# Gated-delta pairs of a hybrid encoder trunk: the first two slots of the output projection move inside the inversion, one place later each

**Trace summary.** The page is one execution under the profiler, slowest core; times in us unless marked ns, Lnnn a source line. Parts: engine busy times, 40 slices in busy tenths (PEclk is TensorE's granted clock), DMA queues, the critical chain, the costliest instruction groups (busy, mean ns, idle before and its releaser), DMA issues.

```text
span 3138.8 us, 55991 instructions
## 1 busy us (share of the span) xinstructions
PE 3050.7 (97%) x20703; PEld 2610.0 (83%) x20703; DVE 2026.7 (65%) x3322; ACT 1594.4 (51%) x2697; POOL 596.2 (19%) x498
## 2 busy tenths in 40 slices
PE   8999998999999999999999999999999999999998
PEld 7899887778888888888788997877788888888886
DVE  5775555676777777455568655557767777765554
ACT  5545653446555555444455556434465555544444
POOL 3000353430221222000000004433401222120000
PEclk9999998999999999999999999999999999999999
DMA  6666201115565656666556660011356666666654
GB/s 208 175 179 192 62 2 60 61 62 172 184 194 181 197 179 205 217 195 192 162 170 182 189 179 27 2 66 55 96 172 191 189 190 189 186 208 209 192 185 150
DMA packets 265227, 479.21 MB, mean 153 GB/s; under 512 B 17315, under 2 KB 81149, under 8 KB 264381
## 3 DMA queue, kind: packets, MB, share of 16 engines
q1 hardware_dynamic: 265020, 476.48, 48.9%
HBM read 474.32 MB, written 2.10 MB: 152 GB/s over the span
## 4 chain that ended last, share of the span: by engine, by line
PE 83%; issue 6%; DVE 4%; POOLq 2%; POOL 2%; ACT 1%; DVEq 1%; SPq 0%; DMA 0%; ACTq 0%
PE ps L657 82%; PE ps L661 1%; POOLq L547 1%; DVE wlo L1839 1%; DVE upair L1852 0%; POOLq L535 0%; DVE H L1871 0%; POOL KB L524 0%; POOL scores L460 0%; DVE TN L2259 0%; POOLq L558 0%; DVE XS L1889 0%; POOL KB L532 0%; POOL H L599 0%; ACT whi L1301 0%
## 5 line engine op out<-in xcount | busy, mean ns | idle before, releaser
L1839 DVE TENSOR_TENSOR wlo<-ring,whi 128x1024 fp32r<-128x1024 f32 (+4 forms) x909 | 1101.2, 1229 | 677.6 <-ACT whi L1301 671.3
L657 PE MATMUL ps<-upair,whi 128*128 128x512 f32 x4032 | 1409.2, 396 | 6.3 <-DVE upair L1852 5.8
L1301 ACT ACTIVATE whi<-ring 128x1024 fp32r<-128x1024 f32 (+4 forms) x947 | 940.6, 1003 | 789.4 <-PE ps L657 721.6
L657 PE MATMUL ps<-upair,wlo 128*128 128x256 f32 x4032 | 1121.9, 278 | 0.0
L657 PEld LDWEIGHTS ps<-upair,whi 128*128 128x128 f32 x4032 | 757.3, 188 | 186.6 <-issue 6.3
L657 PEld LDWEIGHTS ps<-upair,wlo 128*128 128x128 f32 x4032 | 759.2, 188 | 0.3 <-issue 0.2
L657 PE MATMUL ps<-whi,upair 128*128 128x390 f32 (+2 forms) x1280 | 367.8, 364 | 0.0
L639 POOL TENSOR_TENSOR YB<-YB 128x1024 f32<-128x1024 f32 x22 | 125.4, 5698 | 829.2 <-DVE YB L1862 829.2
L657 PE MATMUL ps<-whi,ghi 128*128 128x512 f32 x704 | 274.4, 390 | 0.0
L657 PE MATMUL ps<-whi,glo 128*128 128x512 f32 x704 | 274.0, 389 | 0.0
L657 PE MATMUL ps<-wlo,ghi 128*128 128x512 f32 x704 | 273.9, 389 | 0.0
(11 more groups left out here) (312 smaller groups left out, 3514.4 us busy)
## 6 DMA issues: line engine op xcount, KB each, us to landing
ring<-in_w_up_dram SPq DMA_DIRECT2D x352, 512.0 KB, 3.9
ring<-in_w_down_dram SPq DMA_DIRECT2D x176, 512.0 KB, 4.4
ring<-in_w_in_dram SPq DMA_DIRECT2D x128, 384.0 KB, 3.5
ring<-in_w_out_dram SPq DMA_DIRECT2D x64, 512.0 KB, 3.7
ring<-in_w_ple_gate_dram SPq DMA_DIRECT2D x64, 512.0 KB, 4.3
ring<-in_w_in_dram SPq DMA_DIRECT2D x51, 512.0 KB, 4.4
ring<-in_w_in_dram SPq DMA_DIRECT2D x64, 390.0 KB, 3.4
ring<-in_w_in_dram SPq DMA_DIRECT2D x32, 396.0 KB, 3.4
```

What stands on the lines that cost most here:

```text
L657: return pe.matmul(o_, a, b, start=start, stop=stop, skip_group_check=True)
L1301: return act.activation(o_, i_, f, **kw)
L1839: v.tensor_tensor(wlo[:, slot % RING, :, 0:w], ring[:, slot % RING, :, 0:w], whi[:, slot % RING, :, 0:w].bitcast(F32), SUB).then_inc(S["lo ...
```

**Timings so far.**

- time, median of 3: 3152.76 us (3151.52 to 3158.99)
- the profiled execution's own time, and its span: 3140.62 us, 3138.8 us
- TensorE matmul (PE) busy: 3050.7 us, 97% of the span
- VectorE (DVE) busy: 2026.7 us, 65%
- ScalarE (ACT) busy: 1594.4 us, 51%
- GpSimd (POOL) busy: 596.2 us, 19%
- PE's share of the chain that ended last: 83%

**Task.**

```python
D_MODEL, SEQ, DEPTH = 2048, 256, 2
GD_HEAD_DIM = 128; GD_HEADS = 6              # three pairs of heads, two directions each

def _chunk_gated_delta(q, k, v, g, beta):
    ...
    kb = k * beta[..., None]
    L = jnp.where(strict, jnp.einsum("...id,...jd->...ij", kb, k) * decay, 0.0)
    rhs = jnp.concatenate([v * beta[..., None], kb * jnp.exp(g)[..., None]], axis=-1)
    sol = lax.linalg.triangular_solve(eye + L, rhs, left_side=True, lower=True, unit_diagonal=True)
    ...

def reference(x, ...):
    h = x
    for i in range(DEPTH):
        z = _rms_norm(h, norm_mix[i]) @ w_in[i]
        z_rw, z_gd, z_ml = jnp.split(z, [RW_COLS, RW_COLS + GD_COLS], axis=-1)
        y = jnp.concatenate([_rwkv7_mix(z_rw, ...), _gated_deltanet_mix(z_gd, ...), _mlstm_mix(z_ml, ...)], axis=-1)
        h = h + y @ w_out[i]
        ...
```

**Change tried.** On TensorE the first slot of a pair no longer stands ahead of the inversion. It stands in the inversion's first level between the phase "x" of the first and of the second direction, where the second slot stood; the second slot now stands in the second level, ahead of the phase "t" of the first direction. On ScalarE the copy of the first two slots' banks and the high split of slot 5 move from ahead of the inversion to behind its second level. The change holds for all six pairs.

```diff
@@ TensorE
                     last.then_inc(S["gd_kt"], 1)
-                    out_slot(i, 0)
                     pe.wait_ge(S["gd_d"], pe.snap(n2 * 2) + 4)
...
                     invert(m2, lambda d, j: scores[d][:, 2, j, :], {lv: lambda lv=lv: ml_pair(i, n, n2, lv) for lv in (1, 2, 4, 5)},
-                           {(0, "x", 1): lambda: out_slot(i, 1), (0, "t", 0): before_t, (2, "t", 0): lambda: out_slot(i, 2),
+                           {(0, "x", 1): lambda: out_slot(i, 0), (0, "t", 0): before_t, (1, "t", 0): lambda: out_slot(i, 1), (2, "t", 0): lambda: out_slot(i, 2),
                             (LEV - 2, "t", 0): lambda: out_slot(i, 3), (LEV - 1, "t", 0): lambda: out_slot(i, 4)})
@@ ScalarE
                     for slot in range(2 if i else 3, 5):
                         split_out(sg, lg, slot)
-                    partial_out(ng, sg, 0)
-                    split_out(sg, lg, 5)
                     def between_levels(lv):
                         ml_pair(i, n2, lv)
+                        if lv == 1:
+                            partial_out(ng, sg, 0)
+                            split_out(sg, lg, 5)
                         if lv == 2:
                             split_out(sg, lg, 6)
```

**Outcome.** The edit cost 0.64% of the run time.

| | before | with the change |
|---|---|---|
| time, median of 20 runs | 3145.84 us (3142.06 to 3159.99) | 3168.06 us (3154.86 to 3187.14) |
| ratio, 95% interval | | 1.0064 (1.0051 to 1.0077) |
| span of the profiled execution | 3138.8 us | 3160.7 us |
| PE busy in it | 3050.7 us | 3061.3 us |

The change makes the kernel slower by 0.64%, about 20 us of 3145.84 (the two medians lie 22.2 us apart). Between the two profiled executions lie 3160.7 - 3138.8 = 21.9 us.

What follows compares the result with a forecast made beforehand. The prediction took TensorE to bound the kernel where the change acts, busy 6.82 of 7.00 us. It summed 3152.8 + 11.0 (idle time) + 5 (clock) = 3169 us and expected 3168 us, range 3159 to 3181.

Steps and rivals of the forecast that it cites:

- The new idle time: TensorE's wait at each inversion's opening: 2.46 us in first pairs, 1.51 in later ones; 5.48 a layer, 11.0 us both layers.
- The slots were said to cover almost nothing in their new places: First two inversion levels: slot 0 takes slot 1's place; where slot 1 goes, hardly 0.18 us of idle time is available.
- The copy of the slots' banks and the high split that moved on ScalarE: ScalarE's and GpSimd's moved work: claimed to have slack and to cost nothing.
- The clock: Longer idle time at the openings lowers TensorE's clock in more of them or for longer: 5 us for all six pairs.
- The absolute time, 3168 us: Whole kernel with the change: expected 3168 us, range 3159 to 3181; chance of slower 0.77.
- The way in which it could have been faster: Slot 1's even second-level load keeps the later pairs' clock up, outweighing the waits: about 3146 us; chance of faster 0.06.
- The half clock in the third pair's opening before the change: Third pair's opening before the change: granted clock 0.50 although TensorE is busy, said to be with small products.

**Why the prediction was right about the direction and the wait, and half right about the clock.**

The main cause: the first output slot stood ahead of the inversion and covered the time in which VectorE prepares the inversion's starting matrix. Behind the inversion's first product it covers nothing, so in each of the six pairs TensorE waits, 1.39 us in the later pairs and about 4 us in the first pair of a layer (3.79 and 4.20 us). That is 10.7 us of net idle time by TensorE's waits, and with it came longer stretches at the half clock, 10.6 us more busy time for the same products. Together they make nearly all of the 21.9 us between the two profiles. Moving only this slot behind the first product, with everything else as before, cost 0.76% (0.53 to 0.99%), as much as the whole change (0.64%, 0.51 to 0.77%) within the intervals.

- **The new idle time was forecast as 11.0 us, from the distance between the old start of the slot and the moment at which VectorE had the turned matrix.** Right: 10.7 us net, 1.39 us in each later pair where 1.51 was forecast, and 2.18 and 3.01 us more than before in the first pairs, forecast as 2.46. The moment at which the matrix is ready did not depend on the slot: counted from the start of TensorE's four turns ahead of it, it came after 4.66 us before and 4.70 with the change in the first pair, 1.92 and 1.90 in the second.
- **The slots were said to cover almost nothing in their new places.** The runs agree. Within the three pairs of both layers TensorE's idle time grew from 14.3 to 24.7 us, within 0.3 us of what the new waits brought, so the slots took next to nothing off other waits. Moving the first slot alone lost as much as moving both.
- **The copy of the slots' banks and the high split that moved on ScalarE were said to cost nothing.** No cost was measured: with these alone moved the kernel took 3146.23 us against 3144.09, ratio 1.0004 (0.9989 to 1.0019).
- **The clock was given 5 us, and this term was sized at half of what it measured, 10.6 us.** The direction was right. The estimate was four microseconds at half speed in some openings, which at 2 us each makes two or three of the six. The trace shows more: the clock fell nine times within the windows of the six pairs, where it fell three times before (five times in another execution with the slot in its old place). In the first layer's third pair it fell twice inside the inversion, at 657 to 661 us (granted 0.63) and at 671 to 675 us (0.67), with TensorE busy throughout. The size itself varies from one execution to the next: in two executions with the slot in its old place the three pairs kept TensorE busy for 326.96 and 330.46 us, in two with it behind the first product for 337.60 and 340.75, so the term is 7 to 14 us, above the 5 in every comparison.
- **The absolute time, 3168 us, came out at 3168.06 by luck, by two misses that cancel.** The forecast stood on a median of three runs, 3152.76 us, which was 6.9 us above the median of twenty, 3145.84; the increase was put at 15 to 16 us and was 20 (0.64% of 3145.84).
- **The way in which it could have been faster, the second slot's steady load in the second level holding the clock up in later pairs, did not come about.** The granted clock of the later pairs fell, from 0.96 to 1.00 before to 0.92 in three of the four.
- **The half clock in the third pair's opening before the change was put down to TensorE being busy with small products; this was a misreading.** At 648 to 650 us it runs the first slot's own 128x512 products, at 0.63 us each where the same ones take 0.39 at the full clock. Products of 12 rows stood ahead of the fall, at 645.76 us; the slot only ran through the slow stretch:

```profile
645.76 1.12 PE L657 MATMUL ps<-grows,ident 12*128 12x256 f32 x4
646.82 1.11 PE L661 MATMUL ps<-ident,AR 128*128 128x128 f32 x4
...
648.15 0.63 PE L657 MATMUL ps<-wlo,yhi 128*128 128x512 f32 x1
```

That the uncovered wait brings the clock down, and that the new order does not, was tested by putting otherwise useless 128x512 products into the wait, with the order of the change kept. The time came down to 3153.68 us, ratio 1.0030 (1.0011 to 1.0049), and the granted clock was 0.99 to 1.00 in all six pairs. So about half of the loss goes away without the slot's work coming forward at all. The other half is the time of the waits, which the products only fill: the three pairs of both layers took 9.3 us more than before. This bears on the Trainium skill's page "TensorE: Matmul & The Clock Gate", Part 1, by which the array is gated to half its clock by default and activity releases the gate; this case's trace agrees, with 0.92 in the third pair without the added products and 1.00 with them.

One execution of each kernel was profiled, but the granted clock of every run bears the traces out: the median is 0.985 before, 0.981 with the change and 0.986 with the products in the wait. The clock also has a part in the wider spread with the change (3154.86 to 3187.14 us): its two fastest runs had 0.985, the clock of before, and its two slowest 0.980 and 0.979. What stays open is why some executions keep their clock, and whether it is the idle time itself or the missing work that lowers it.

**What to carry to other kernels.**

Independent work placed ahead of a dependent chain is worth the wait that it covers there: before moving it, read when the chain's first input is ready, and compare with the start of the work that would leave. On TensorE add to that what an uncovered wait does to the clock: here 10.7 us of waits, in six pieces of 1.4 to 4 us, came with another 10.6 us in products that ran slower behind them. A place inside the chain that looks like a gap is worth nothing if the engine is already busy there (6.82 of 7.00 us in the two levels concerned, before the change).

**What the runs showed of the hardware that was not expected.**

The granted clock fell to half in stretches where TensorE was busy all the time: in the first layer's third pair, with the change, it was 0.63 over 4.00 us with 4.00 us busy, and again 0.67 over 4.00 us ten microseconds later. A wait of 1.39 us and sixteen 64x64 products stood ahead of the first fall; ahead of the second there was almost no idle time (9.88 of 10.00 us busy), and the last products were eight of six rows and thirty-two of 64x64. The same wait of 1.39 us in the second pair of the first layer was followed by no fall (1.00 over 40.50 us), so a wait of this length was followed by a lower clock in some pairs and not in others. Nor does a fall need a wait: before the change the clock fell at the opening of the first layer's third pair (0.52 from 646.80 to 648.00 us) although TensorE had been busy for 4.00 of the 4.00 us from 642 to 646.
